# Index and B attention scores computed two heads at a time on half the rows, with three products

## The diff under test

The index queries and the B queries are stored like the A queries: pairs of heads on two halves of the partitions, high and low parts in separate tiles. `idx_pair` replaces `idx_scores`, and `pair_scores` does the B heads as well. The query turns shrink from 4 to 2 transposes (index) and from 8 to 4 (B), with one PSUM bank and one pair of copies for B in place of two. Pair 4 (B heads 0 and 1) stands before the value product of A head 3, pair 5 (heads 2 and 3) after that of head 5. Pair 6 stands behind the turn of tile 0 and pair 7 behind that of tile 4. The masks are at j = 0, 1, 4, 5 in place of 0 to 3, the exponentials one tile later each. `normalise_a(1)` moves ahead of the first plo, the turn of ya moves from tile 4 to tile 3, and bank 1 joins the turn banks at tile 6 in place of 4.

```diff
 LAG_B = 2
-SCORES_J = {0: 12, 1: 13, 2: 14, 3: 15}
+MASK_J = {0: 12, 1: 13, 4: 14, 5: 15}
+PAIR_J = {0: 6, 4: 7}
 OUT1_J = 5
 UV_J = 2
 PART_A = ((), (0, 1), (), (2, 3), (), (4, 5), (), (), (6, 7))
-YA_J, YB_J = 4, 7
+YA_J, YB_J = 3, 7
...
 USES = [(("iq",), "V"), (("ik", 0), "V"), (("ik", 1), "V"), (("ckv", 0), "A"), (("ckv", 1), "A"),
         (("kb", 0), "A"), (("kb", 1), "A"), (("kbT", 0), "V"), (("kbT", 1), "V"), (("qa",), "V")]
 USES += [(("K", p, n), "A") for p in range(HA // 2) for n in range(2)]
-USES += [(("qb", 0), "V"), (("qb", 1), "V")]
+USES += [(("qb",), "V")]
 for _h in range(HA):
     USES += [(("P", _h, 0), "A"), (("P", _h, 1), "V")]
 for _g in range(2):
...
 USES.append((("yb", 1), "V"))
 USE_AT = {name: n for n, (name, _) in enumerate(USES)}
-FIRST_PB = USE_AT[("PB", 0, 4)]
+FIRST_PB = USE_AT[("PB", 0, 6)]
 TURN_BANKS = [4 + n % 2 for n in range(FIRST_PB)]
 TURN_BANKS += [(4 + FIRST_PB % 2, 4 + (FIRST_PB + 1) % 2, 1)[(n - FIRST_PB) % 3] for n in range(FIRST_PB, len(USES))]
...
             return psum[:, 2 * (i % 2):2 * (i % 2) + 2, :].rearrange("p a b -> p (a b)")
+        def idx_place(n):
+
+            p, half, e = n // 4, n // 2 % 2, n % 2
+            return 2 * p + e, half
+
+        def idx_bank(n):
+            return psum[:, 2 * (n % 2) + n // 2 % 2, :]
+
         def values_a(head):
             c = head % GH * P
             return psum[:, B_VALUES[head // GH], c:c + P]
...
             exps(0)
             exps(1)
             key_high(3)
-            for n in range(2):
-                part_high(("qb", n), (qbst[0:HD, 4 * n:4 * n + 4, :].rearrange("p h q -> p (h q)"),
-                                      tbank(("qb", n), slice(0, HD))))
+            part_high(("qb",), (qbhi[:, :, :].rearrange("p n q -> p (n q)"), tbank(("qb",))))
             evac("V", 5)
             def p_copy(head):
...
                 pb_high(0, j)
                 if j == YA_J:
                     y_high(("ya",), 0, 4)
-                if j - 1 in SCORES_J:
-                    exps(SCORES_J[j - 1])
+                if j - 1 in MASK_J:
+                    exps(MASK_J[j - 1])
                 if j in (4, 5):
                     w_high(out0 + 2 + j)
                 if OUT1_J <= j:
...
                     ins = three(psum[:, unit_bank(n), 0:w], *x(k), hi[:, k, 0:w], lo[:, k, 0:w], k == 0, k == KT - 1)
                 ins.then_inc(s_proj, 1)
-            def idx_scores(n):
-                head, half = divmod(n, 2)
-                if n >= 4:
-                    pe.wait_ge(s_isum, n - 3)
-                if n < 4:
+            lanes = (slice(0, HD), slice(HD, P))
+
+            def idx_pair(p, half):
+
+                if p:
+                    pe.wait_ge(s_isum, 2 * half + 2)
+                else:
                     pe.wait_ge(s_fea, T // 2 + 1)
                     pe.wait_ge(s_fed, T // 2)
-                if n == 0:
                     pe.wait_ge(s_fv, freed(USE_AT[("ik", 1)])[1])
-                dst, q = psum[:, 2 * (head % 2) + half, :], iqst[:, head * P:(head + 1) * P]
                 cols = slice(half * 512, (half + 1) * 512)
-                te.matmul(dst, q, ikhi[:, cols], start=True, stop=False)
-                te.matmul(dst, q, iklo[:, cols], start=False, stop=True).then_inc(s_isc, 1)
+                for n, (q, k) in enumerate(((iqhi, ikhi), (iqhi, iklo), (iqlo, ikhi))):
+                    for e in range(2):
+                        ins = te.matmul(idx_bank(4 * p + 2 * half + e), q[lanes[e], p, :], k[lanes[e], cols],
+                                        start=n == 0, stop=n == 2)
+                        if n == 2:
+                            ins.then_inc(s_isc, 1)
             def key_turn(p):
                 pe.wait_ge(s_rk, TA)
...
             def idx_query():
                 pe.wait_ge(s_iqr, 1)
-                turn(("iq",), [own_i[:, j * HD:(j + 1) * HD] for j in range(IH)])
+                turn(("iq",), [own_i[:, p * P:(p + 1) * P] for p in range(IH // 2)])
             unit("K", 0)
             unit("K", 1, {6: idx_query})
-            unit("K", 2, {1: idx_keys, 5: lambda: [idx_scores(n) for n in range(4)]})
-            unit("K", 3, {1: lambda: [idx_scores(n) for n in range(4, 6)],
-                          3: lambda: [idx_scores(n) for n in range(6, 2 * IH)]})
+            unit("K", 2, {1: idx_keys, 5: lambda: [idx_pair(0, half) for half in range(2)]})
+            unit("K", 3, {1: lambda: idx_pair(1, 0), 3: lambda: idx_pair(1, 1)})
             unit("ZA", 0)
             unit("K", 4)
             pe.wait_ge(s_ckvn, T)
...
                     pe.wait_ge(s_fv, freed(USE_AT[("qa",)])[1])
                 else:
                     pe.wait_ge(s_mk, 2 * p)
-                pe.wait_ge(s_keylow, 2 * (p + 1))
-                lanes = (slice(0, HD), slice(HD, P))
-                for cols in (slice(0, 512), slice(512, NKA)):
-                    for n, (q, k) in enumerate(((qahi, khi), (qahi, klo), (qalo, khi))):
+                if p < HA // 2:
+                    pe.wait_ge(s_keylow, 2 * (p + 1))
+                    last = NKA
+                    parts = [(q[:, p, :], k[:, p, :]) for q, k in ((qahi, khi), (qahi, klo), (qalo, khi))]
+                else:
+                    pe.wait_ge(s_fv, freed(USE_AT[("qb",)])[1])
+                    last = SEQ
+                    parts = [(q[:, p - HA // 2, :], k[:, :]) for q, k in ((qbhi, kbhi), (qbhi, kblo), (qblo, kbhi))]
+                for cols in (slice(0, 512), slice(512, last)):
+                    for n, (q, k) in enumerate(parts):
                         for e in range(2):
-                            ins = te.matmul(score_banks(2 * p + e)[:, cols], q[lanes[e], p, :], k[lanes[e], p, cols],
+                            ins = te.matmul(score_banks(2 * p + e)[:, cols], q[lanes[e], :], k[lanes[e], cols],
                                             start=n == 0, stop=n == 2)
-                            if n == 2 and cols.stop == NKA:
+                            if n == 2 and cols.stop == last:
                                 ins.then_inc(s_sc, 1)
-
-            def scores(i):
-                pe.wait_ge(s_mk, i - 1)
-                dst = score_banks(i)
-                head = i - HA
-                if head % GH == 0:
-                    pe.wait_ge(s_fv, freed(USE_AT[("qb", head // GH)])[1])
-                for cols in (slice(0, 512), slice(512, SEQ)):
-
-                    te.matmul(dst[:, cols], qbst[:, head, :], kbhi[:, cols], start=True, stop=False)
-                    ins = te.matmul(dst[:, cols], qbst[:, head, :], kblo[:, cols], start=False, stop=True)
-                ins.then_inc(s_sc, 1)
             def p_turn(head):
                 pe.wait_ge(s_ex, head + 1)
...
             def query_turns():
                 pe.wait_ge(s_rq, 2)
-                for n in range(2):
-                    turn(("qb", n), [qraw[:, (4 * n + j) * HD:(4 * n + j + 1) * HD] for j in range(4)])
+                turn(("qb",), [qraw[:, p * P:(p + 1) * P] for p in range(HB // 2)])
             pair_scores(0)
             unit("V", 5, {3: lambda: key_turn(3), 7: query_turns})
...
             pair_scores(3)
             values(2)
             p_turn(4)
+            pair_scores(4)
             values(3)
-            scores(8)
             p_turn(5)
             values(4)
-            scores(9)
             p_turn(6)
             values(5)
-            scores(10)
+            pair_scores(5)
             p_turn(7)
-            scores(11)
             values(6)
             values(7)
...
             for j in range(T):
                 pb_turn(0, j)
-                if j in SCORES_J:
-                    scores(SCORES_J[j])
+                if j in PAIR_J:
+                    pair_scores(PAIR_J[j])
                 if j >= LAG_B:
                     pb_values(0, j - LAG_B)
                 if j == YA_J:
...
             both = [P, T, 2, HD]
             v.tensor_tensor(ikdup[:, :, :, :], ik.unsqueeze(2).to_broadcast(both),
                             rs_i[:, 0:T].unsqueeze(2).unsqueeze(3).to_broadcast(both), ALU.mult).then_inc(s_ikr, 1)
-            part_low(("iq",), (iqst[HD:P, :], tbank(("iq",), slice(0, HD)), iqst[0:HD, :]))
+            part_low(("iq",), (iqlo[:, :, :].rearrange("p n q -> p (n q)"), tbank(("iq",))[:, 0:IH * HD],
+                               iqhi[:, :, :].rearrange("p n q -> p (n q)")))
             dve.wait_ge(s_gi, 64)
             dve.wait_ge(s_one, 2)
             for n in range(2):
...
             dve.wait_ge(s_caus, 16)
             dve.wait_ge(s_iqr, 2)
             for n in range(2 * IH):
-                head, half = divmod(n, 2)
+                head, half = idx_place(n)
                 cols = slice(half * 512, (half + 1) * 512)
                 dve.wait_ge(s_rel, n + 1)
                 if head:
-                    dve.wait_ge(s_isum, n - 1)
-                v.scalar_tensor_tensor(score[:, cols], psum[:, 2 * (n // 2 % 2) + n % 2, :], iw[:, head:head + 1],
```

(26 more changed lines are left out.)

## The program it belongs to

```python
proj = rmsnorm(x) @ w_in                        # 1024 x 3524, split into the parts below
qa, ka, va, za, qb, ckv, zb, iq, ik, iw = split(proj)
# A: 8 heads of dilated window attention over 64 dimensions, gated by silu(za)
# B: the indexer has 4 heads of 64 dimensions and one shared key
index = sum_h(iw[:, h] * relu(iq[:, h] @ ik.T))  # causal; top 256 keys of each query
# B attention: 8 heads of 64 dimensions, one shared key kb, one shared latent ckv
p = softmax(where(selected, qb[:, h] @ kb.T * 64**-0.5, -inf))
o_b[:, h] = (p @ ckv) @ w_uv[h]                 # gated by silu(zb)
out = rmsnorm(x + concat(rmsnorm(o_a), rmsnorm(o_b)) @ w_out)
```

## Baseline

| what | before |
|---|---|
| median of 3 runs | 215.93 us (215.34 to 216.26) |
| the profiled execution | 215.62 us, span of its slowest core 213.8 us |
| granted TensorE clock, mean of a core | 0.99 to 1.00 |
| busy in the span: PE / DVE / ACT / POOL | 194.0 / 156.3 / 134.8 / 117.4 us |
| 50 to 62 us (index scores): PE / DVE / ACT / POOL busy | 12.00 / 6.36 / 7.85 / 8.42 us |
| 62 to 98 us: the same | 34.43 / 33.99 / 23.23 / 31.70 us |
| 109 to 141 us: the same | 32.00 / 27.47 / 17.36 / 25.36 us |
| 155 to 167 us (last A values, B heads 0 to 3): the same | 12.00 / 7.31 / 9.12 / 3.88 us |
| 167 to 184 us (group 0 tiles, B heads 4 to 7): the same | 14.96 / 12.09 / 14.07 / 5.24 us |
| ScalarE's wait for TensorE ahead of the za evacuation at 70.45 us | 4.12 us |

### Its profile

How to read it: one execution, slowest core, us unless ns; L and a number is a source line. 1 busy time by engine, 2 the same in 40 slices (tenths; PEclk the granted TensorE clock), 3 DMA queues, 4 the chain that set the end, 5 groups by cost and what they waited for, 6 DMA issues and landing times.

```text
span 213.8 us, 3330 instructions; the slowest of 8 cores (212.2 to 213.8 us)
## 1 busy us (share of the span) xinstructions
PE 194.0 (91%) x1122; PEld 166.5 (78%) x1122; DVE 156.3 (73%) x348; ACT 134.8 (63%) x279; POOL 117.4 (55%) x135
## 2 busy tenths in 40 slices
PE   0399999999999999989999999999999987999980
PEld 0299999999888977848878888868999876788650
DVE  3369999585669999999899999726657495545452
ACT  2569999186584895626544324885967689954132
POOL 2224332357819699999999919950423303982011
PEclk9999999999999999999999999999999999999996
DMA  4998898721631076295651650000153200560002
GB/s 75 228 333 265 222 278 250 202 94 52 182 112 49 17 194 188 67 311 154 207 171 54 213 129 2 0 0 3 42 159 98 82 20 0 141 153 3 0 2 98
DMA packets 13681, 25.91 MB, mean 121 GB/s; under 512 B 2272, under 2 KB 3424, under 8 KB 13664
## 3 DMA queue, kind: packets, MB, share of 16 engines
q1 hardware_dynamic: 13664, 25.70, 41.8%
HBM read 25.17 MB, written 0.52 MB: 120 GB/s over the span
## 4 chain that ended last, share of the span: by engine, by line
PE 38%; POOL 5%; ACT 3%; issue 3%; DVE 3%; POOLq 0%; DVEq 0%
PE psum L840 7%; PE psum L845 7%; PE psum L847 7%; PE psum L846 7%; PE psum L1039 5%; POOL wlo L431 5%; PE psum L1005 2%; PE psum L1018 1%; PE psum L1019 1%; PE psum L1118 1%; ACT phi L564 1%; DVE plo L1178 1%; ACT yhi L564 1%; ACT whi L554 1%; DVE sm L1397 1%
## 5 line engine op out<-in xcount | busy, mean ns | idle before, releaser
L431 POOL TENSOR_TENSOR wlo<-wraw,whi 128x512 fp32r<-128x512 f32 x56 | 70.7, 1295 | 38.8 <-ACT whi L554 36.9
L845 PE MATMUL psum<-whi,uhi 128*128 128x512 f32 (+1 forms) x128 | 50.8, 397 | 1.5 <-POOL wlo L431 1.4
L846 PE MATMUL psum<-wlo,uhi 128*128 128x512 f32 (+1 forms) x128 | 49.0, 383 | 0.0
L847 PE MATMUL psum<-whi,ulo 128*128 128x512 f32 (+1 forms) x128 | 49.0, 383 | 0.0
L554 ACT ACTIVATE whi<-wraw 128x512 fp32r<-128x512 f32 (+1 forms) x62 | 36.5, 625 | 9.5 <-DMA wraw<-wrest 9.3
L1336 DVE TENSOR_SCALAR_CACHE_REDUCE hits<-score,cand 128x1024 uint8<-128x1024 f32 x31 | 39.6, 1279 | 1.0
L845 PEld LDWEIGHTS psum<-whi,uhi 128*128 128x128 f32 x128 | 24.2, 189 | 8.0 <-POOL wlo L431 4.3
L847 PEld LDWEIGHTS psum<-whi,ulo 128*128 128x128 f32 x128 | 24.2, 189 | 4.0
L846 PEld LDWEIGHTS psum<-wlo,uhi 128*128 128x128 f32 x128 | 24.3, 190 | 3.3
L473 POOL TENSOR_TENSOR flo<-fraw,fhi 128x516 fp32r<-128x516 f32 x8 | 10.5, 1311 | 20.8 <-ACT fhi L591 20.8
L1178 DVE TENSOR_TENSOR plo<-psum,phi 128x512 fp32r<-128x512 f32 x16 | 11.1, 691 | 11.4 <-PE psum L847 5.7
(11 more groups left out here) (225 smaller groups left out, 431.7 us busy)
## 6 DMA issues: line engine op xcount, KB each, us to landing
wraw<-wrest SPq DMA_DIRECT2D x56, 256.0 KB, 3.3
xraw<-xt SPq DMA_DIRECT2D x7, 512.0 KB, 8.5
fraw<-wfirst SPq DMA_DIRECT2D x8, 258.0 KB, 6.3
wraw<-wkeys SPq DMA_DIRECT2D x6, 224.0 KB, 6.5
xraw<-xt SPq DMA_DIRECT2D x2, 256.0 KB, 5.5
caus<-caus SPq DMA_DIRECT2D x1, 512.0 KB, 5.0
h<-xrows SPq DMA_DIRECT2D x1, 512.0 KB, 4.7
fgain<-fgain SPq DMA_DIRECT2D x1, 512.0 KB, 6.5
```

The costliest lines, as they stand in the source:

```text
L431: g.tensor_tensor(split_of(c, 1)[:, k, 0:CHUNK_W[c]], raw, hi, ALU.subtract).then_inc(s_wlo, 1)
L845: te.matmul(dst, xh, wh, start=first, stop=False, **kw)
L846: te.matmul(dst, xh, wl, start=False, stop=False, **kw)
L847: return te.matmul(dst, xl, wh, start=False, stop=last, **kw)
```

## A guess before measuring

The prediction took TensorE to bound both places where the change acts, 50 to 62 and 155 to 167 us. Its terms, -0.8 - 0.6 - 0.9 + 0.7 + 0.2 = -1.4 us, gave 214.5 us, range 213.1 to 215.9.

## Measured

The kernel now needs 1.1% more time.

| | before | after |
|---|---|---|
| median | 215.34 us (5 runs, 215.26 to 216.26) | 218.31 us (5 runs, 216.19 to 219.06) |
| ratio after / before | | 1.011, 95% interval 1.008 to 1.014 |
| in a repeat | 215.37 us (9 runs) | 218.89 us (4 runs), ratio 1.016 (1.013 to 1.018) |
| profiled execution | 215.62 us | 216.19 us |
| spans of its cores | 212.2 to 213.8 us | 213.7 to 214.4 us |

The change makes the kernel slower, by 3.0 us in the first measurement and 3.5 in the repeat, where a gain of 1.4 us was predicted. The profiled execution is the fastest of its five, so its trace shows only part of the loss; the rest appears in the experiments. Two executions, one of the kernel before (235.62 us) and one of the kernel with index pairs alone (236.49 us), had four cores at a mean granted clock of 0.82 to 0.92 and are left out of every median and ratio here.

The account below looks back on a forecast made before the run.

Parts of the forecast that it names:

- A pair of heads takes six steps for eight: Index and B scores: a pair over 1024 keys takes 1.40 us for 1.87; six pairs make 2.8 us less.
- Of the index gain 0.8 us reaches the end: Index gives 1.15 us, but VectorE's search, moving up about 0.7, holds the B query turn; 0.8 us counted.
- The B query turn and its copies save 0.6 us: At the B query turn ahead of the A probability turns: the turn and its copies give 0.6 us.
- The exponential of head 11 comes 0.7 us late for the first B turn: Behind pair 5: two masks and one exponential, about 4.1 us, against 3.3 us of TensorE's work; 0.7 us lost.
- 167 to 184 us: 0.9 us of matmuls saved, 0.2 us lost in all: Group 0: pairs 6 and 7 save 0.9 us, but exponentials of heads 14 and 15 come two tiles later; 0.2 lost.
- The rival outcome that the prediction gave: Late exponentials stop TensorE ahead of group 1 for 2 us, front gain is lost to the search: 216.4 us.

## Looking back

### Why the prediction was wrong

The change was forecast to save 1.4 us (214.5 us) and cost 3.0 (218.31 us against 215.34; 3.5 in a repeat). The main cause is in group 0 of the B values, the stretch from the first turn (transposes by TensorE) of B probabilities to the first product of the output projection. Scoring two heads in one piece there makes a core 1.4 us slower, and the waits that TensorE gets let its clock fall on some cores, which costs the slowest ones 1.5 us more. What was to pay for it, fewer matmul steps, saved almost nothing.

- **A pair of heads takes six steps for eight, so 0.47 us less, 2.8 us in all.** The step count and the 0.23 us a step were right, the term was mis-sized. Every change between matmuls over 64 rows and over 128 costs about 0.2 us (0.1 in the last one before and 0.1 in the first one behind), 0.4 us a visit. With the index pairs alone, the stretch from the index query turn to the latents' turn became 26.89 us for 26.80, where 1.15 us less was forecast, and the kernel went from 215.37 to 216.02 us. The two B pairs ahead of group 0 gained 0.1 us each: the first took 1.59 us, with 0.1 more in the turn ahead and 0.1 in the value product behind, so 1.79 us, where two single heads added 1.88 (0.94 each, the shorter neighbour counted). The stretch from the first A probability turn to the first B turn became 25.00 us for 24.12, through two waits of TensorE listed as 0.29 and 0.62 us. This could be read before. The A pairs in the old trace took 1.24 us a block (151.62 to 152.86 us) for three steps of 0.233 and three of 0.117, which are 1.05. The Trainium skill, in TensorEngine Tiling (Array Packing), under Key Properties, says that changing the tiling mode "drains the TensorE". The trace agrees, with 0.1 us on each side of a change.
- **Of the index gain 0.8 us reaches the end, because the search moves up by 0.7 us.** Wrong: counted from the index query turn the search started 0.5 us later on every core (15.23 us for 14.69). The 1.15 us that were to carry it had not come, and the steps left behind the last pair did cost: on the profiled core ScalarE's last two relu steps began 12.97 us behind the query turn for 12.65, and VectorE's two sums took 1.60 us for 1.41. Nor did the search hold the B query turn: in the kernel before it ended anywhere from 85.4 to 88.2 us behind the index query turn, and the B query turn came at 92.3 to 92.6 us on all cores. After the change it came at 92.63 us for 92.36, and those 0.3 us stood there already at the turn of the shared B key (53.94 for 53.67).
- **The B query turn and its copies save 0.6 us.** Right. From the B query turn to the first A probability turn it took 1.16 us for 2.09, and 0.29 us of the 0.93 came back as a wait for the low part of the B queries. With the query turn 0.27 us later, the first A probability turn stood 0.67 us sooner after the index query turn than before.
- **The exponential of head 11 comes 0.7 us late for the first B turn.** Right: TensorE waited 0.62 us for it.
- **167 to 184 us: 0.9 us of matmuls saved, 0.2 us lost in all.** This is the step that failed most. The loss was 1.39 us on a core at full clock (18.75 us for 17.36). I blamed lateness of heads 14 and 15, and on a core at full clock that is not it: single heads in the same late order took 17.47 us. What costs there is the piece. With four single-head products in the late order but two behind one tile, and no B score on 64 rows, it was 18.93 us. While TensorE works through 1.6 us of scores, the turn of tile 5 stands behind them. ScalarE, in order, has the rounding of tile 5 ahead of the exponential of head 14; that exponential started 1.3 us later after the first B turn (12.2 us for 10.9) than with one head a tile, and so did the first turn of group 1. Put earlier, pair 7 waited 2.12 us for the second of its two pairs of banks, where one head had needed only the first, and group 0 took 18.28 us. The rival outcome that the prediction gave, 216.4 us with TensorE stopped for 2 us ahead of group 1, had the stop right (1.48 us) and was still 1.9 us too low.
- **No step spoke of TensorE's clock.** Before, TensorE was busy 14.96 us of the 17 from 167 to 184 us, now 13.50. In a repeat of the changed kernel four of eight cores ran part of this stretch at 1.2 GHz, matmuls 0.43 us apart for 0.23, and took 20.28 us for 18.75. Filling two waits with nine redundant matmuls took the core executions with a mean granted clock of 0.989 or less from 17 of 32 to none of 48, and the kernel from 218.89 to 217.09 us. Lateness does matter here: single heads in the late order, with TensorE's waits moved, had 10 of 40 such core executions and took 217.21 us for 215.37. The Trainium skill, in TensorE: Matmul & The Clock Gate, under Part 1, says that a gate halves the clock by how busy the engine has lately been. The traces agree: all 16 falls in the profiled executions of four kernels show their first slow step at most 1.7 us behind the end of a wait of TensorE in group 0, and there is none when the waits are filled. The time is that of the slowest of 8 cores, so one core in eight is enough to lose it: the profiled execution of the changed kernel had no such core and took 216.19 us, the other four had and took 218.3 to 219.1.

The sum, for a core at full clock: -0.67 us up to the first A probability turn, +0.88 to the first B turn, +1.39 in group 0, +0.0 behind it, which is +1.6 us. The filled kernel, which has all of this and no low clock, was measured 1.7 us above the kernel before beside it (217.09 against 215.43). The low clock adds 1.5 us to the cores that it meets, and together they make about the 3.0 us measured.

Which core gets the low clock, in the same instruction stream, stays open; the waits of cores with and without it are equal until it falls. The waits were filled together, so which of the two matters was not tried, though all the falls seen began before the second (at most 9.2 us behind the first B turn, the second wait ends at 16.2). That the order of single heads is the best for group 0 was not tried either.

### What to carry to other kernels

Count a packed or row-tiled matmul with its changes of form: take the block's length from the start of the matmul ahead to the second one behind it, in an existing trace, and pack only where enough steps stay in one form. Joining two pieces of work on an in-order engine saves steps but holds back everything behind it and needs the resources of both at once; look at which other engine's queue waits for the instruction behind the piece. And where TensorE is close to continuous, a change that removes work from a stretch bound by another engine can make nothing but waits, and waits can cost clock; compare all cores' clocks in several executions, since one profile may show none of it.

### What the runs showed of the hardware

- Two matmuls of 512 columns on different 64-row halves go together, 0.23 us for both, like one over 128 rows. A change between the two forms costs 0.2 us, 0.1 on each side of it (0.30, 0.34, 0.32 and 0.32 us for 0.20, 0.23, 0.23 and 0.20 around the first index pair).
- The clock fell to 1.2 GHz in the middle of group 0, in four different kernels, and cost 1.5 us each time (1.52 to 1.56 between the medians of cores with and without it). In three of them no single wait in group 0 ahead of it was longer than 1.3 us (2.1 in the fourth). With the same instructions and the same waits some cores kept their clock.
- Nine redundant matmuls in TensorE's waits made the changed kernel 1.8 us faster (217.09 us for 218.89).
